# A transformer-like layer on eight cores: feed-forward weights cast from DRAM to DRAM, separate value temporaries for tile 0, and a new order of the streams

## The diff under test

Back weights are copied from float32 to bf16 scratch in DRAM by GpSimd's queue, six at a time, during the front of tiles 0 and 1; tile 0's back then loads them like every later tile does, and SyncE stores only the front weights. Tiles 0 and 1 have value temporaries and statistics of their own. The first weight comes as two halves with a semaphore each. The wait for the constants stands at `pe_inner` and no longer ahead of all TensorE work. TensorE's wait ahead of the embedding gate is now for the last step of the next tile's first norm, not for the reloaded residual. All strings of turns and banks are new.

```diff
+NCOPY = 6
 TURNS = {                       # pe, act, dve, pool, sp and bank are all new; shown: the start of two
     "pool": (
-        "x3 c5 x1 f3 x4 f3 w1 f23 p1 x4 f16 w1 b1 w2 b2 w1 b2 w1 b1 w1 b2 w1 b1 w2 b4 w1 b1 w2 b3 w1 b3 w1 b1 w1 b4 w1 "
+        "f1 x4 f1 x2 f1 x2 c2 f3 c1 f1 c1 f2 w6 f1 w1 c1 f2 w3 f1 w3 f1 w1 f1 w2 f1 w1 f1 w1 f1 w1 f1 w5 f1 w1 f2 w1 f1 "
+        "w2 f1 w5 f1 w1 f1 w1 f1 w2 f2 w2 p1 x4 f16 b45 x4 p1 b44 x4 p1 b44 x4 p1 b44 x4 p1 b44 x4 p1 b44 p1 b44 p1 b43"),
...
-        tv = ta[:].rearrange("p (b h) t -> p b (h t)", h=2)
+        bnst = sb("bnst", [128, 8, 2, 6], F32)      # was 4; mv, rsv and nmv likewise
+        tvs = [[[ta[:, 2 * b + q, :] for q in range(2)] for b in range(2)],
+               [[tb[:, 4, :], tb[:, 5, :]], [gs[:, 0, 0:TT], gs[:, 1, 0:TT]]]]
...
-        WS = Ring(list(range(NSLOT)), [("first", allow), ("b0", B_SLOTS), ("f", F_SLOTS), ("b", B_SLOTS), ("last", allow)])
+        WS = Ring(list(range(NSLOT)), [("first", allow), ("f", F_SLOTS), ("b", B_SLOTS), ("last", allow)])
-        tm_of = {("mix", 0): (4, 5), ("mix", 1): (6, 7), ("gate", 0): (4, 5, 6, 7)}
+        tm_of = {("mix", 0): (4, 5, 6, 7), ("gate", 0): (4, 5, 6, 7)}
...
         def load(Q, ph, key, src, cols, readers):
+            own_cast = t == 0 and not is_back(key)
...
+            if own_cast:
+                if key == ("u", 0, 0):
+                    Q.e.dma_start(out=wsl[i][:, 0:1024], in_=src[:, 0:1024]).then_inc(*d_u.did())
+                    Q.e.dma_start(out=wsl[i][:, 1024:2048], in_=src[:, 1024:2048]).then_inc(s_wc[i], 16)
+                else:
+                    Q.e.dma_start(out=wsl[i][:, 0:cols], in_=src).then_inc(s_wc[i], 16)
                 return
-            Q.e.dma_start(out=wsl[i][:, 0:cols], in_=src).then_inc(s_wc[i], 16)
+            first_ = (key[0], 0) + key[2:]
+            if is_back(key):
+                Q.wait_ge(*d_cb[copies.index(first_) % NCOPY].at(*first_))
+            else:
+                Q.wait_ge(*d_st[WS.of(*first_)].at(*first_))
+            Q.e.dma_start(out=wsl[i][:, 0:cols], in_=scr(key, cols).ap()).then_inc(s_w[i], 16)
...
+        def copy(Q, key, src, cols):
+            n = copies.index(key)
+            if n >= NCOPY:
+                Q.wait_ge(*d_cb[n % NCOPY].at(*copies[n - NCOPY]))
+            Q.e.dma_start(out=scr(key, cols).ap(), in_=src).then_inc(*d_cb[n % NCOPY].did(*key))
...
         def pe_front(P, tiles):
-            P.wait_ge(*dve_f.at("const"))
...
         def pe_v(P, t, tbs):
-            if t == 1:
-                P.wait_ge(*dve_f.at("vn", 0, 3))
...
                         if dj == 0 and 0 < t < NT - 1:
-                            P.wait_ge(*d_rr[0].at(t))
+                            P.wait_ge(*(dve_o.at("aff", t + 1, 7) if t + 2 < NT else dve_b.at("l2mul", t - 1, 7)))
...
         def act_v(A, t, part):
-                    elif t == 1:
-                        A.wait_ge(*dve_f.at("vn", 0, b + 2))
...
         def pool_wb(Q):
-            for key, src, cols, last in b_weights(0):
-                load(Q, "b0", key, src, cols, last)
+            for key, src, cols, readers in b_weights(0):
+                copy(Q, key, src, cols)
...
-        def sp_store_b(S):
-            for key, src, cols, last in b_weights(0):
-                store(S, key, cols)
...
         def sp_wb(S):
-            for t in range(1, NT):
+            for t in range(NT):
```

More of the change, by code:

```diff
@@ L42 @@
     "pe": (
[17 rows of a table removed]
-    "act": (
[16 rows of a table removed]
-    "dve": (
[22 rows of a table removed]
[16 rows of a table added]
+    "act": (
[20 rows of a table added]
+    "dve": (
[26 rows of a table added]
     "pool": (
[2 rows of a table removed]
[2 rows of a table added]
     "sp": (
[9 rows of a table removed]
-    "bank": (
-        "0123456701234567012435627356012301546723017526014375142603751427614203710345267103647203516435720164"
-        "3576235701630154726301256701432514670325146072354160723541726035417260356043172435565403651027346527"
-        "3463452176034521760345217603452176034521760345217603452176034521760345127630451452176430521674132056"
-        "1374205617342506173425061734250617342056147561304562371652304716523407615237615240317405231674052674"
-        "3276143201476325014675032416705210523467046715023167450743150742631504726361357204617352046173520461"
-        "7352046173520461735204617352406175235340617254360173201756301452710456327104562371062734562715634270"
-        "1563401524107524675102436750136245701634763425016501736427015361527361540273651402072314650712346507"
-        "1234650712346507123465071234650712345607134232560714352067124671302675341765302417653042176045376045"
-        "2145372145372145624105623054162730514736250143720372651435140732601457345607345216073542161067423510"
-        "4672351046723510467235104672351046723510467253104726765310427561304623047163057240357162403571264031"
-        "2465712407165243071653072503472514703256147306125743016541652730173046152430761072461075324617053234"
-        "2605173402651734026517340265173402651734026517340265713406526271340567231402514063214765041763250417"
-        "6352041357641357205764205764205712503712637501246370546127305642364217056705346213057465713465720134"
-        "6752010314526703514267035142670351426703514267035142670351427603542141760352471063512635401637425367"
-        "4012536740215360251740253401725634017634273654270543627105463102745630175017246304635107256341034251"
-        "0347625104376265213704653217046532170465321704653217046532170465321740653271460357420156347021563470"
-        "216534702165347021635470216354702163547021635470216354702163547021"
[8 rows of a table added]
@@ new lines @@
+    "bank": (
+        "0123456701234567012435627356012301546725367201564372640153726047160453765302417064175304261742530617"
+        "4521345206140657231542310652743127065437120564371205643712064545063450716235440607230154036571420356"
+        "7147260413725604137256041372560413725604137256041372560413725604137256401327564560456045160342571547"
+        "2603154720631514762031542706315420763512076543102453176024531760245316741620375641205367412053412607"
+        "4216530745321067453120670453126705342601573412560134725470125476301257463031024657314026573140265731"
+        "4026573140265731402657314026573142057631240517405175146075143620754163027456230145703415621534621537"
+        "0415367213560472104357621045376271045362704136750241530675412301275301264753021647457316024517360245"
+        "1736024517360245173602451736024517360245137026453170521705260517260541372650147325614302675032671465"
+        "7031246570246351264370512706453127046531527046315702635471024673540216721546721305467123050456237104"
+        "2563710425637104256371042563710425637104256371042657130462574125741742351742036517243056127360542715"
+        "0247364702364701524703164073521645207136452701361452703615240317562470531724605461705463217056432127"
+        "1043562741035627410356274103562741035627410356274103562740156327041576415763574163572401637542106734"
+        "2056317506314237150462371562307463201574615327046152370476152304715630721456231072564316472316405723"
+        "1460575273601452673014526730145267301452673014526730145267301452637140523671246712412607412650374162"
+        "0573461035726147562103215603215476215043251076432765140327615403427615034762504173621570416235723415"
+        "7230641573206461452073612450736124507361245073612450736124507361245703612574062371052476032154760321"
+        "546703215467032154607321546073215460732154607321546073215460732154"
@@ L326, in build @@
         lbw = sb("lbw", [128, 3, 8], F32)
-        bnst = sb("bnst", [128, 4, 2, 6], F32)
-        mv = sb("mv", [128, 4, 2], F32)
-        rsv = sb("rsv", [128, 4], F32)
-        nmv = sb("nmv", [128, 4], F32)
+        bnst = sb("bnst", [128, 8, 2, 6], F32)
+        mv = sb("mv", [128, 8, 2], F32)
+        rsv = sb("rsv", [128, 8], F32)
+        nmv = sb("nmv", [128, 8], F32)
         epst = sb("epst", [128, 3], F32)
@@ L344, in build @@
                 [arena[:, 18 + 2 * q:20 + 2 * q, :].rearrange("p a t -> p (a t)").rearrange("p (b c) -> p b c", c=256) for q in range(2)]]
+        tvs = [[[ta[:, 2 * b + q, :] for q in range(2)] for b in range(2)],
+               [[tb[:, 4, :], tb[:, 5, :]], [gs[:, 0, 0:TT], gs[:, 1, 0:TT]]]]
+        tvw = [[ta[:, 2 * b:2 * b + 2, :].rearrange("p q t -> p (q t)") for b in range(2)],
+               [tb[:, 4:6, :].rearrange("p q t -> p (q t)"), None]]
         sbfs = [sbf[:], pbf[:].rearrange("p s (b c) -> p s b c", c=128)]
@@ L375, in build @@
         s_wc = [sem(f"d_wc{i}") for i in range(NSLOT)]
+        d_cb = [Count(sem(f"d_cb{i}"), 16) for i in range(NCOPY)]
+        d_u = Count(sem("d_u"), 16)
         d_st = [Count(sem(f"d_st{i}"), 16) for i in range(NSLOT)]
-        counts = [pe_f.main, pe_f.side, pe_o, pe_b, act_f.main, act_f.side, act_o, act_b, dve_f.main, dve_f.side, dve_o, dve_b, pool_f, pool_b, d_cst, d_bs, d_ws, d_wpp, d_p]
```

(74 more changed lines are left out.)

## What the kernel has to compute

```python
D_MODEL, SEQ, D_FF, PLE_DIM = 1024, 4096, 2816, 256     # BATCH = 8, one per core
h = x @ w_in                    # 8 column groups of 1024: u, v, q, f_pre, i_in, og, g_a, g_b
y_a = sgu_mixer(gelu(u), gelu(v), ...)      # u * (W_s LN(v) + b) in blocks of 128 positions
y_b = hgrn2_mixer(q, f_pre, i_in, og, ...)  # recurrence, 8 heads, 128x128 state, chunks of 64
merged = sigmoid(g_a) * (y_a @ w_branch[0]) + sigmoid(g_b) * (y_b @ w_branch[1])
x = layer_norm(ALPHA * x + merged @ w_out, ln1_g, ln1_b)
ffn = (gelu(causal_dwconv3(x @ w_gate)) * (x @ w_val)) @ w_down      # w_up = [w_gate | w_val]
ple = sigmoid(x @ ple_w_gate) * (p @ ple_w_proj)
x = layer_norm(ALPHA * x + ffn + ple, ln2_g, ln2_b)
```

## The kernel as it stood

| | |
|---|---|
| time, median of 3 runs | 2596.85 us (2582.11 to 2697.44) |
| the profiled execution's own time | 2587.99 us |
| its span (slowest core; all: 2562.6 to 2586.4) | 2586.4 us |
| TensorE busy | 2427.9 us, 94% |
| VectorE / ScalarE busy | 1627.6 us, 63% / 1451.7 us, 56% |
| mean granted TensorE clock of that core | 0.974 |

### One profiled run, no edit

How to read it: one execution, slowest core, us unless ns; L and a number is a source line. 1 busy time by engine, 2 the same in 40 slices (tenths; PEclk the granted TensorE clock), 3 DMA queues, 4 the chain that set the end, 5 groups by cost and what they waited for, 6 DMA issues and landing times.

```text
span 2586.4 us, 37897 instructions; the slowest of 8 cores (2562.6 to 2586.4 us)
## 1 busy us (share of the span) xinstructions
PE 2427.9 (94%) x13154; PEld 1232.4 (48%) x13154; DVE 1627.6 (63%) x2887; ACT 1451.7 (56%) x2429; POOL 181.8 (7%) x484
## 2 busy tenths in 40 slices
PE   6997998798999899989999899998999999998997
PEld 3555443354544455445554455544555445543443
DVE  2667448454766567476684757746676666757564
ACT  3886226364835569256772658626584466924352
POOL 2000001110100001000010000000010000100010
PEclk9998999899999999999999999999999999999998
DMA  9755959988544646465554655445554454552642
GB/s 185 163 108 109 191 122 196 212 200 216 188 163 159 192 139 209 147 196 152 173 176 148 195 153 194 155 155 175 172 188 156 160 189 135 204 180 89 215 147 82
DMA packets 122583, 432.22 MB, mean 167 GB/s; under 512 B 13600, under 2 KB 13728, under 8 KB 122400
## 3 DMA queue, kind: packets, MB, share of 16 engines
q1 hardware_dynamic: 104544, 376.04, 43.9%
q0 software_dynamic: 17856, 53.75, 14.4%
HBM read 411.65 MB, written 71.83 MB: 187 GB/s over the span
## 4 chain that ended last, share of the span: by engine, by line
PE 85%; DMA 8%; DVE 3%; ACT 2%; issue 1%; SPq 0%; POOL 0%; ACTq 0%; POOLq 0%; DVEq 0%
PE pg L491 62%; PE pg L692 11%; PE pg L606 4%; PE pg L535 3%; DMA sb_resid<-scr_r 2%; DMA sb_wsl<-w_up 2%; DMA scr_gt<-sb_wsl 1%; DMA sb_xbf<-xT 1%; PE pg L681 1%; DMA sb_wsl<-w_dn 1%; PE pg L656 1%; PE pg L649 0%; PE pg L650 0%; PE pg L638 0%; PE pg L629 0%
## 5 line engine op out<-in xcount | busy, mean ns | idle before, releaser
L491 PE MATMUL pg<-sb_xbf,sb_wsl 128*128 128x512 bf16 x6400 | 1455.3, 384 | 88.6 <-DMA sb_resid<-scr_r 32.7
L491 PEld LDWEIGHTS pg<-sb_xbf,sb_wsl 128*128 128x128 bf16 x6400 | 627.6, 99 | 848.4 <-issue 140.2
L692 PE MATMUL pg<-sb_arena,sb_wsl 128*128 128x512 bf16 x1408 | 315.4, 380 | 8.9 <-DMA sb_wsl<-w_dn 8.8
L692 PEld LDWEIGHTS pg<-sb_arena,sb_wsl 128*128 128x128 bf16 x1408 | 136.7, 98 | 165.2 <-issue 11.3
L835 ACT ACTIVATE sb_ta<-pg 128x512 f32<-128x512 f32 x112 | 67.0, 598 | 263.8 <-PE pg L491 263.8
L1231 DVE SCALAR_TENSOR_TENSOR sb_tb<-sb_gs,sb_cst,sb_tb 128x512 f32<-128x512 f32 x176 | 131.7, 748 | 110.9 <-ACT sb_tb L925 93.9
L1137 DVE SCALAR_TENSOR_TENSOR sb_ta<-sb_ta,pg 128x512 f32<-128x512 f32 x112 | 77.0, 687 | 196.2 <-PE pg L491 195.3
L917 ACT ACTIVATE sb_gs<-pg 128x512 f32<-128x512 f32 x176 | 104.8, 596 | 158.9 <-PE pg L491 152.4
L1341 POOL COPY sb_cy<-sb_gs 128x2 f32<-128x2 f32 x176 | 57.6, 327 | 1476.0 <-ACT sb_gs L917 1473.6
L1245 DVE TENSOR_TENSOR sb_arena<-pg,sb_tb 128x512 bf16<-128x512 f32 x176 | 115.5, 687 | 50.3 <-PE pg L491 45.7
L925 ACT ACTIVATE sb_tb<-pg,sb_cst 128x512 f32<-128x512 f32 x176 | 136.8, 777 | 0.0
(11 more groups left out here) (209 smaller groups left out, 3015.4 us busy)
## 6 DMA issues: line engine op xcount, KB each, us to landing
sb_wsl<-scr_gt SPq DMA_DIRECT2D x77, 512.0 KB, 3.8
sb_wsl<-scr_vl SPq DMA_DIRECT2D x77, 512.0 KB, 3.7
sb_wsl<-scr_dn SPq DMA_DIRECT2D x56, 512.0 KB, 3.7
sb_wsl<-w_in POOLq DMA_DIRECT2D x32, 512.0 KB, 10.3
outT<-sb_resid SPq DMA_DIRECT2D x28, 512.0 KB, 7.3
sb_wsl<-scr_pg SPq DMA_DIRECT2D x28, 512.0 KB, 4.1
sb_resid<-xT SPq DMA_DIRECT2D x24, 512.0 KB, 7.9
sb_wsl<-scr_u SPq DMA_DIRECT2D x24, 512.0 KB, 3.5
```

The costliest lines, as they stand in the source:

```text
L491: m = P.e.matmul(out[:], lhsT=w[:, k * 256 + j * 128:k * 256 + (j + 1) * 128], rhs=rhs[:, k, :], start=(k == 0), stop=(k == KC - 1))
L692: m = P.e.matmul(outs[s][:], lhsT=w[:, k * 256 + s * 128:k * 256 + (s + 1) * 128], rhs=arena[:, k0 + k, :], start=(k0 + k == 0), stop=(k0 ...
```

## Expected

TensorE, busy 94% of 2586.4 us, was taken to bound the kernel; 4 + 8 + 25 + 8 + 22 = 67 us off 2597 gives 2530 us, 8 in 10 between 2490 and 2578.

## Timing with the edit

Run time went up by 1.9%.

| | before | after |
|---|---|---|
| time, median | 2608.44 us (4 runs, 2582.11 to 2697.44) | 2642.65 us (4 runs, 2640.67 to 2881.31) |
| ratio after to before | | 1.0189, 95% interval 1.0124 to 1.0254 |
| span of the profiled execution, slowest core | 2586.4 us | 2639.7 us |
| TensorE busy | 2427.9 us | 2452.5 us |
| mean granted clock of that core | 0.974 | 0.961 |

The kernel became slower by 1.9%; 2530 us had been forecast.

A forecast was written before the change was run, and what follows sets the result against it.

The forecast's parts named there:

- "nearly fit": First 400 us: 38 copies at 3.7 us of all engines, 141 us, against about 110 us free; no cost counted.
- A way to a slower kernel: Copies crowd transfer engines and hold up front weights; at twice 3.7 us TensorE starves 70 us or more, 2660 us; slower 0.07.
- the 67 us of gains: Whole kernel: forecast sum of 4 + 8 + 25 + 8 + 22 us, off 2597 us.
- a first weight that comes in halves: Start: the first weight holds the first matmuls for 17.8 us; its half comes perhaps 4 us sooner.
- value paths that no longer share a temporary: Two first tiles, partly in the stretch 200 to 250 us: ending the shared temporaries should give 8 us.
- feed-forward weights that wait for no store: Tile 0's feed-forward: matmuls lost 27 us to cast loads waiting for stores; copies made ahead give 25 us back.
- the clock there: Tile 0's feed-forward: the clock had fallen to 0.86; about 8 us more expected by the clock.
- 22 us forecast from TensorE's new wait ahead of the embedding gate: Later tiles: 32.7 us in 5 residual waits; 22 us counted, as part returns as a wait on VectorE or a bank.
- The rest of the order I count as nothing: Later tiles: the rest of the new order, beyond the gate wait, was counted as no gain or loss.

## Afterwards

### Why the prediction was wrong

The kernel was forecast to fall from 2597 to 2530 us. It rose by 1.9% (ratio 1.0189, interval 1.0124 to 1.0254), to 2642.65 us, beyond the stated 2578 us. The main cause is the 38 copies of feed-forward weights from DRAM to DRAM with a cast: they took the transfer engines from the weights of the front, which tiles 0 and 1 were waiting for. With one copy made instead of 38 and all else kept, the kernel ran in 2546 to 2565 us, 1.4% faster than before and about 87 us faster than with them; tile 0's first output left at 605 us, against 701 us with the copies and 659 us before the change. All of that difference lies ahead of the front's last weight: it was issued at 344.4 us with one copy and at 439.8 us with 38, and from there to tile 0's first output the two took 260.6 and 260.9 us.

**The step that failed: the copies "nearly fit" into the free time of the transfer engines.** The prediction had set 141 us of copying against 110 us of free engine time in the first 400 us, 31 us too much by its own figures, and counted nothing for it, "as the last ones are needed only after 500 us". The runs show 95 us in the place of that nothing. Two things were wrong.

- Size. Casting queue 0 was busy for 83.9% of the first 400 us, 336 us, and moved 42.70 MB. The 19.4 MB of copies (34 of 0.524 MB, 4 of 0.393) leave 23.3 MB of other casts. At the rate of the kernel with one copy (27.79 MB in 47.6% of 400 us, 6.85 us for 1 MB) these take 160 us, so the copies took about 176 us, 4.8 us for a weight and not 3.7. This is an estimate by difference; the same reckoning gives 4.7 us with twelve copies in flight, 4.5 us with 16 of them moved behind the front and 4.3 us with the copies spread out. With the 290 us that the engines had worked before, the need is 466 us in 400; with the 279 us that they worked in the kernel with one copy it is about 451. The overshoot of 51 to 66 us is of the size of the 62 us by which TensorE's idle time there grew (53 to 115 us).
- Place. When the copies are needed does not matter, only that they stand ahead of front weights. Copies and front weights go out on one queue. Eight slots of front weights were issued first; then all 38 copies went out between 13 and 293 us, ahead of or between most of the other front weights, and a front weight took 42.6 us to land instead of 10.3. The Trainium skill, DMA: Bandwidth & Descriptors, section "Two DMAs through the same engine are not ordered", says that within one queue of one transfer engine descriptors start in order. By that rule a weight waits for what was issued ahead of it on its queue, and the landing times agree: 42.6 us with six copies allowed in flight, 51.0 us with twelve.

The share of 0.6 that the engines had from 100 to 250 us misled as well. Before, that stretch cost little idle time up to 200 us, and each weight landed in 10 us; four times that delay was more than the slots ahead of TensorE covered, and its clock fell too, to between 0.65 and 0.75 from 150 to 300 us. On the profiled cores the front's last weight went out 89 us late (443 against 354 us). The new idle time in the first 400 us is 62 us. The slower clock is about the rest: busy time multiplied by the missing part of the clock, stretch by stretch over the first 400 us, sums to 44.5 us after and 14.4 us before, 30 us more.

**A way to a slower kernel was named, with the right mechanism and too little weight.** The prediction said that the copies could crowd the transfer engines and hold up front weights on the one issuing queue, for 2660 us, if a copy cost twice 3.7 us; slower by over 2% had a chance of 7%. The time came within 18 us of that, though a copy cost only some 1.3 times 3.7 us: the price of 70 us set on it was low, since its own figures, 282 us of copies less 110 us of room less the 67 us of gains, leave 105 us. Of the two halves the crowding is real. The holding up is not a cost of its own: with twelve copies in flight the queue waited 26.5 us for earlier copies and not 189 us, and the time was the same (2641.42 us).

**Better places do not make the copies free.** With 16 of them put behind the front its last weight was issued 44 us sooner, but the block held up GpSimd's small copies for the convolution, and the time was 2625 to 2646 us. With the copies spread out, the front was on time and its output weights and the first feed-forward weights were late instead; tile 0's first output came at 665 us, 60 us after that of the kernel with one copy, and the kernel took 2571 and 2608 us, which does not say whether it is faster than before (2579 to 2591 us beside it). The Trainium skill, DMA: Bandwidth & Descriptors, section "Issuing engines are not separate DMA queues", says that transfers from any issuing engine end on the same 16 transfer engines and interleave. The trace agrees: with the copies spread out, from 350 to 400 us, GpSimd's casts took 67.2% and SyncE's stores and loads 21.1% of the same engines, at a DMA share of 0.89, and TensorE was busy for 34.95 of those 50 us.

**The gains forecast for tile 0 were 45 us: 4 for a first weight that comes in halves, 8 for value paths that no longer share a temporary, 25 for feed-forward weights that wait for no store, 8 for the clock there. Without the cost of the copies it was 53.5 us.** That is how much sooner tile 0's first output came with one copy than before (605.0 against 658.5 us). Up to the front's last weight the gain was 10.8 us (355.2 to 344.4), for a forecast of 4 + 8 = 12. It fits the value path: TensorE was busy for 41.21 us of the stretch 200 to 250 us, against 33.33. From there to tile 0's first output the gain was 42.7 us (303.3 to 260.6), for a forecast of 25 + 8 = 33, and the kernel with all copies has it too (260.9 us). The 4 us for the first weight in halves did not come: with all copies TensorE had 8.20 us of work in the first 25 us against 7.23, with one copy 8.00. A wait of 13.4 us on an input tile stands where the weight's was; it was 13.7 us with one copy, so it is not the copies' work. GpSimd's queue now issues the first weight ahead of the input tiles (at 1.55 us, the tiles from 2.73 us on); before, the tiles came first (from 1.55 us, the weight at 5.28 us).

**Later tiles, 22 us forecast from TensorE's new wait ahead of the embedding gate: not seen.** The wait for the reloaded residual, 32.7 us, did go. But with the new wait alone put into the old kernel the ratio was 0.9964 with an interval of 0.9917 to 1.0011, some 9 us and not clear of noise, and some 25 us of small waits stood elsewhere. In the changed kernel the trace has two new waits in its place, 39.3 us together. One is 26.0 us on a value weight: on SyncE's queue its load stands behind a residual load that waits for an output store, 10.81 us in one tile. The other is 13.3 us on ScalarE. The later tiles took 1919.1 us against 1908.6 us in the profiled executions, and 1907.2 to 1921.9 us in the four other kernels with the same order there. So no gain is seen, and whether there is a loss of some 10 us is open, as single cores of one kernel differ by more. "The rest of the order I count as nothing" is the second step in doubt; what the position of the load costs was not tried.

For the profiled executions, as means over the cores, the account is this: tile 0 gained 53.5 us, the copies cost 95.7 us (605.0 to 700.7), the later tiles took 10.5 us more; together 52.7 us slower, from 2567.1 to 2619.8 us at the last tile's first output.

### What to carry to other kernels

Moving transfers earlier is paid in the stretch that they move into: add up the engine time of all that will lie there, with the rate of the new form and not that of the old one, and if the sum is over the stretch, what is issued first is served first, whatever is needed first. Landing time from issue is the figure to watch, since a load that stood 10 us ahead of its use starves the engine when it takes 40. And a wait that a profile shows at one line is worth only what is left when the next wait behind it is counted.

### What the runs showed of the hardware

- A cast from float32 in DRAM to bf16 in DRAM took about 4.8 us of all 16 transfer engines for 0.524 MB written, an estimate by difference worked out above (4.3 to 4.7 us in the three other runs with all copies), and the casts from DRAM into SBUF 3.6 us (6.85 us for 1 MB written).
- More transfers in flight moved hardly more bytes: 42.70 MB in the first 400 us with six copies allowed, 43.26 MB with twelve, at queue shares of 83.9% and 84.2%; a cast load took 51.0 us and not 42.6 us to land.
- TensorE's granted clock, 1.00 (2.4 GHz) in full stretches, fell to means of 0.67, 0.73 and 0.65, between its levels of 1.2 and 2.4 GHz, in stretches where it stood idle for 14.5 of 25 us, 14.9 of 50 us and 26.3 of 50 us. A stretch with 12.8 of 50 us idle had 0.91. It was back at 1.00 from 400 to 450 us, where it worked without a break.
